# Attention scores with the 64-row rotary product in two row tiles of TensorE, and the mask added by VectorE

## The edit

The mask rows leave the products. The rotary product contracts 64 rows, and alternates from bank to bank between partitions 0 to 63 and 64 to 127; for this the rotary queries and keys are copied by DMA to the upper partitions. The order within a unit alternates, so that six rotary products of two units follow one another, then six products of 128 rows, with the spread (or other small work) of an odd unit between its two kinds. The mask, one value for each 256 keys, is added by VectorE in the instruction that copies the scores. The queue that later transposes issues ten more copies per layer.

```diff
@@ -157,6 +158,12 @@
     return u // 16, u // 4 % 4, (u // 16) * 4 + u % 4
 
 
+def rotary_rows(u, c):
+
+
+    return slice(0, 64) if (u + c) % 2 else slice(64, 128)
+
+
 def pool_terms(j, g):
 
 
...
@@ -593,20 +603,42 @@
                             banks.turn = (6 - sum(s[0] in TILE_STEPS for s in steps[steps.index(step):])) % 8
                         small_tile(l, step)
 
-            def scores(l, u):
+            def nope(l, u, first):
+
                 _, h, t = unit(u)
                 for c in range(3):
-                    b, free = banks.take(("S", l, u, c), bank=3 * (u % 2) + c)
-                    for s, v in at("pe", free, ("kn out", l, h, c), ("qn out", l, h, t // 4)):
-                        e.wait_ge(s, v)
-                    e.matmul(psG[b], qnT[h][:, t * 128:(t + 1) * 128], knT[h][:, c * 512:(c + 1) * 512],
-                             start=True, stop=False)
-                    for s, v in at("pe", ("ctxk", l) if c == 0 else ("kr bf", l, c - 1), "poolconst",
-                                   ("qr out", l, h, t // 4)):
-                        e.wait_ge(s, v)
-                    ins = e.matmul(psG[b], qrT[h][0:68, t * 128:(t + 1) * 128], krall[0:68, c * 512:(c + 1) * 512],
-                                   start=False, stop=True)
-                ins.then_inc(sig("pe_s", ("S", l, u)), 1)
+                    b = banks.of["S", l, u, c]
+                    for s, v in at("pe", free_of["S", l, u, c], ("kn out", l, h, c), ("qn out", l, h, t // 4)):
+                        e.wait_ge(s, v)
+                    ins = e.matmul(psG[b], qnT[h][:, t * 128:(t + 1) * 128], knT[h][:, c * 512:(c + 1) * 512],
+                                   start=first, stop=not first)
+                return ins
+
+            def rotary(l, u, first):
+
+                _, h, t = unit(u)
+                for c in range(3):
+                    rows = rotary_rows(u, c)
+                    copied = rows.start == 64
+                    for s, v in at("pe", free_of["S", l, u, c], ("ctxk", l) if c == 0 else ("kr bf", l, c - 1),
+                                   ("kr both", l, c - 1) if c and copied else None,
+                                   ("qr both" if copied else "qr out", l, h, t // 4)):
+                        e.wait_ge(s, v)
+                    ins = e.matmul(psG[banks.of["S", l, u, c]], qrT[h][rows, t * 128:(t + 1) * 128],
+                                   krall[rows, c * 512:(c + 1) * 512], start=first, stop=not first)
+                return ins
+
+            def scores(l, u, between):
+                for c in range(3):
+                    _, free_of["S", l, u, c] = banks.take(("S", l, u, c), bank=3 * (u % 2) + c)
+                if u % 2 == 0:
+                    rotary(l, u, True)
+                    nope(l, u, False).then_inc(sig("pe_s", ("S", l, u)), 1)
+                    between()
+                else:
+                    nope(l, u, True)
+                    between()
+                    rotary(l, u, False).then_inc(sig("pe_s", ("S", l, u)), 1)
 
             def spread(l, p):
 
...
@@ -672,15 +704,17 @@
                 ins.then_inc(sig("pe_stat", ("st", DEPTH, "q", q)), 1)
 
             def attention(l):
-                for s in range(NU):
-                    scores(l, s)
+                def between(s):
 
                     for i in {2: (0, 1), 3: (2, 3), 4: (4, 5), 5: (6,)}.get(s, ()):
                         ramp_piece(l, i)
+                    if s >= 5 and s % 2 == 1:
+                        spread(l, (s - 5) // 2)
+
+                for s in range(NU):
+                    scores(l, s, functools.partial(between, s))
                     if s >= 6 and s % 2 == 0:
                         values(l, (s - 6) // 2)
-                    if s >= 5 and s % 2 == 1:
-                        spread(l, (s - 5) // 2)
 
 
                 banks.turn = 0
...
@@ -1181,8 +1215,12 @@
                 for s, v in at("dve", ("S", l, u), ("exp", l, u - 2) if u > 1 else ("conv", l, 1),
                                ("conv", l, 0)):
                     e.wait_ge(s, v)
-                e.tensor_scalar(out=ssb[u % 2], in0=psS[u % 2][:, :], scalar1=1.0, scalar2=None, op0=ALU.mult,
-                                op1=ALU.min, accum_out=lowest[:, u % 4:u % 4 + 1]).then_inc(
+                seq = unit(u)[2] // 2
+                mask = small["maskb"][:, seq * 6:(seq + 1) * 6].unsqueeze(2).broadcast_to([128, 6, 256])
+                e.tensor_tensor_reduce(out=ssb[u % 2].rearrange("p (a b) -> p a b", a=6),
+                                       in0=psS[u % 2][:, :].rearrange("p (a b) -> p a b", a=6), in1=mask, scale=1.0,
+                                       scalar=3.0e38, op0=ALU.add, op1=ALU.min,
+                                       accum_out=lowest[:, u % 4:u % 4 + 1]).then_inc(
                     sig("d_sc", ("Sc", l, u), *[("free", ("S", l, u, c)) for c in range(3)]), 1)
 
             def reciprocal(l, p):
...
@@ -1391,16 +1429,14 @@
             def load_kr(l):
                 for s, v in at("pool", ("S", l - 1, NU - 1) if l else None):
                     e.wait_ge(s, v)
-                e.dma_start(out=krall[0:64, 0:512], in_=dr["ctx_krT"][l, :, :]).then_inc(
-                    sig("ctxk%d" % l, ("ctxk", l), by=16), 16)
+                for rows in (slice(0, 64), slice(64, 128)):
+                    e.dma_start(out=krall[rows, 0:512], in_=dr["ctx_krT"][l, :, :]).then_inc(
+                        sig("ctxk%d" % l, ("ctxk", l), by=16), 16)
 
             def load_pool():
                 e.dma_start(out=poolA[:], in_=dr["poolA"][:]).then_inc(sig("poolA", "poolA", by=16), 16)
 
             def pool_consts():
-                for h in range(4):
-                    e.dma_start(out=qrT[h][64:68, :], in_=dr["maskq"][:, :]).then_inc(sig("constp", by=16), 16)
-                e.dma_start(out=krall[64:68, :], in_=dr["maskk"][:, :]).then_inc(sig("constp", by=16), 16)
                 e.dma_start(out=ident[:, :], in_=dr["ident"][:, :]).then_inc(sig("constp", by=16), 16)
                 for s, v in at("pool", "zero pw"):
                     e.wait_ge(s, v)
...
@@ -1539,6 +1575,18 @@
                         e.wait_ge(s, v)
                     e.dma_start(out=dr["ckvT_out"][l, i * 128:(i + 1) * 128, :], in_=ckvT[:, i, :]).then_inc(
                         sig("ckvo%d" % i, ("ckvo", l, i), by=16), 16)
+                for half in range(2):
+                    for s, v in at("sp", ("kr bf", l, half)):
+                        e.wait_ge(s, v)
+                    keys = slice(512 + half * 512, 1024 + half * 512)
+                    e.dma_start(out=krall[64:128, keys], in_=krall[0:64, keys]).then_inc(
+                        sig("kboth%d" % half, ("kr both", l, half), by=16), 16)
+                for h in range(4):
+                    for half in range(2):
+                        for s, v in at("sp", ("qr out", l, h, half)):
+                            e.wait_ge(s, v)
+                        e.dma_start(out=qrT[h][64:128, hsl(half)], in_=qrT[h][0:64, hsl(half)]).then_inc(
+                            sig("qboth%d" % (2 * h + half), ("qr both", l, h, half), by=16), 16)
                 for u in range(NU):
                     p = u // 2
 
...
@@ -1565,6 +1613,7 @@
 
     _, m = build_once({}, ["any"])
     nc, _ = build_once(dict(m.made), sorted(m.count))
+    mybir.codegen_inst_isa_subclasses(nc)
     return nc
 
 
...
@@ -1679,13 +1728,10 @@
             m["cvec"] = pvec(c_ctx)
             m["ctx_ckvT"] = np.zeros((DEPTH, 256, 512), np.float32)
             m["ctx_krT"] = np.zeros((DEPTH, 64, 512), np.float32)
-            seq = np.arange(T) // 256
-            mq = np.zeros((4, T), np.float32)
-            mq[seq, np.arange(T)] = 1.0
-            mk = np.full((4, NKEY), BIG, np.float32)
+            mb = np.full((128, 4, 6), BIG, np.float32)
             for j in range(4):
-                mk[j, 512 + np.where(seq == j)[0]] = 0.0
-            m["maskq"], m["maskk"] = mq, mk
+                mb[:, j, 2 + j] = 0.0
+            m["maskb"] = mb.reshape(128, 24)
             m["cs"] = cs_p
             m["poolA"] = blocks_p
             m["convfix"] = np.ones((128, 1), np.float32)
```

More of the change, by code:

```diff
@@ L1 @@
 import contextlib
+import functools
 import numpy as np
@@ L38 @@
 CONST_A = ("cvec", "b_modT", "g_normT")
-CONST_B = ("g_qT", "g_kvT", "pool_sT", "conv_wT", "g_finalT", "convfix")
+CONST_B = ("g_qT", "g_kvT", "pool_sT", "conv_wT", "g_finalT", "convfix", "maskb")
 RING_ORDER = {0: (1, 2, 0), 1: (0, 1, 2)}
@@ L227, in build_once @@
     din("xT", (D, T)); din("cvec", (128, 8)); din("ctx_ckvT", (DEPTH, 256, 512)); din("ctx_krT", (DEPTH, 64, 512))
-    din("maskq", (4, T)); din("maskk", (4, NKEY)); din("cs", (128, T)); din("poolA", (128, 2176))
+    din("maskb", (128, 24)); din("cs", (128, T)); din("poolA", (128, 2176))
     din("convfix", (128, 1)); din("ident", (128, 128))
@@ L264, in build_once @@
             ("g_qT", (128, DEPTH, 3)), ("g_kvT", (128, DEPTH, 2)), ("pool_sT", (128, DEPTH, 2)),
```

(8 more changed lines are left out.)

## The computation

```python
NOPE_DIM, ROPE_DIM, MLA_HEADS, DEPTH, PAST_LEN = 128, 64, 4, 2, 512

def mla_attention(q_nope, q_rope, k_nope, k_rope, v):
    def one(args):
        qn, qr = args
        s = (jnp.einsum('bqhd,bkhd->bhqk', qn, k_nope)
             + jnp.einsum('bqhr,bkr->bhqk', qr, k_rope)).astype(jnp.float32) * ATTN_SCALE
        p = jax.nn.softmax(s, axis=-1).astype(v.dtype)
        return jnp.einsum('bhqk,bkhd->bqhd', p, v)
...
def mixer_layer(...):
    h = rmsnorm(x, g_norm) * (1.0 + scale[:, None]) + shift[:, None]
    u = h @ w_in
    ...
    attn = mla_attention(q_nope, q_rope, k_nope, kr_all, v)
    ...
    mixed = jnp.concatenate([jax.nn.silu(g_mla) * attn, jax.nn.silu(g_pool) * pool,
                             jax.nn.silu(g_conv) * conv], axis=-1)
    y = x + gate[:, None] * (mixed @ w_out)
```

## Baseline

| | |
|---|---|
| time, median of 3 runs | 471.38 us (471.14 to 473.99) |
| span of the profiled execution, slowest core | 468.1 us (cores: 465.7 to 468.1) |
| PE (TensorE) busy | 427.6 us, 91% |
| DVE (VectorE) busy | 317.6 us, 68% |
| ACT (ScalarE) busy | 247.3 us, 53% |
| POOL (GpSimd) busy | 99.5 us, 21% |
| TensorE clock granted, mean of the cores | 0.979 to 0.985 |
| share of the chain that ended last, score lines | PE L607 7%, PE L602 7% |

### Profiler output for the unedited kernel

How to read it: one execution, slowest core, us unless ns; L and a number is a source line. 1 busy time by engine, 2 the same in 40 slices (tenths; PEclk the granted TensorE clock), 3 DMA queues, 4 the chain that set the end, 5 groups by cost and what they waited for, 6 DMA issues and landing times.

```text
span 468.1 us, 9174 instructions; the slowest of 8 cores (465.7 to 468.1 us)
## 1 busy us (share of the span) xinstructions
PE 427.6 (91%) x2947; PEld 235.4 (50%) x2996; DVE 317.6 (68%) x515; ACT 247.3 (53%) x385; POOL 99.5 (21%) x198
## 2 busy tenths in 40 slices
PE   0659989999999999999999899999999999999992
PEld 0224455645454566565554344644444556665581
DVE  1348407958766899986437617558776999985486
ACT  0810039441328888886336967131328878885452
POOL 0640020531614122224202000000504222221000
PEclk9979989999999999999999999999999999999997
DMA  6999999999499899999858964255381999999036
GB/s 204 222 166 172 173 186 163 161 189 152 84 152 166 143 176 214 168 184 179 140 91 151 149 128 91 35 145 82 59 153 25 189 191 178 196 172 159 1 129 232
DMA packets 118751, 69.66 MB, mean 149 GB/s; under 512 B 104220, under 2 KB 106908, under 8 KB 117040
## 3 DMA queue, kind: packets, MB, share of 16 engines
q0 software_dynamic: 11760, 32.29, 43.5%
q1 hardware_dynamic: 106512, 36.73, 39.9%
q10 hardware_dynamic: 432, 0.04, 0.1%
HBM read 69.35 MB, written 6.82 MB: 163 GB/s over the span
## 4 chain that ended last, share of the span: by engine, by line
PE 73%; DMA 14%; DVE 4%; issue 3%; ACT 3%; POOL 2%; SPq 1%; DVEq 0%; ACTq 0%; POOLq 0%
PE psS L479 17%; PE psO L628 9%; DMA ring<-w_in 9%; PE psS L641 8%; PE psS L607 7%; PE psS L602 7%; PE psO L479 4%; PE psS L557 3%; DMA xT_s<-xT 2%; DMA work<-work 2%; PE psS L523 2%; PE psS L335 2%; PE psS L549 2%; PE psO L509 1%; PE psS L509 1%
## 5 line engine op out<-in xcount | busy, mean ns | idle before, releaser
L1184 DVE TENSOR_SCALAR_CACHE_REDUCE work<-psS 128x1536 f32<-128x1536 f32 x64 | 111.9, 1755 | 17.2 <-ACT work L849 7.2
L479 PE MATMUL psS<-hT,ring 128*128 128x512 bf16 x430 | 102.2, 382 | 2.1 <-ACT hT L769 1.2
L849 ACT ACTIVATE work<-work,lowest 128x1536 bf16<-128x1536 f32 x52 | 81.4, 1567 | 2.9 <-DVE work L1184 2.6
L607 PE MATMUL psS<-krall,qrT 68*128 68x512 bf16 x192 | 72.9, 379 | 1.3 <-issue 0.5
L602 PE MATMUL psS<-knT,qnT 128*128 128x512 bf16 x176 | 66.7, 379 | 2.2 <-DVE work L1184 2.1
L479 PEld LDWEIGHTS psS<-hT,ring 128*128 128x128 bf16 x440 | 42.4, 98 | 51.9 <-issue 4.6
L628 PE MATMUL psO<-work,hT 128*128 128x256 bf16 x384 | 47.1, 272 | 0.8 <-DMA work<-work 0.7
L628 PEld LDWEIGHTS psO<-work,hT 128*128 128x128 bf16 x384 | 37.1, 97 | 13.3 <-issue 3.1
L641 PE MATMUL psS<-mixT,ring 128*128 128x512 bf16 x170 | 39.0, 379 | 0.4
L1430 POOL TENSOR_TENSOR work<-work,mixT 128x256 f32<-128x256 f32 x32 | 21.5, 671 | 76.7 <-ACT work L856 76.7
L806 ACT ACTIVATE mixT<-psS,bias 128x512 bf16<-128x512 f32 x13 | 8.5, 689 | 49.4 <-DVE bias L947 40.7
(11 more groups left out here) (198 smaller groups left out, 669.1 us busy)
## 6 DMA issues: line engine op xcount, KB each, us to landing
ring<-w_in POOLq DMA_DIRECT2D x9, 1024.0 KB, 13.5
work<-w_mod POOLq DMA_DIRECT2D x27, 256.0 KB, 9.4
xT_s<-xT SPq DMA_DIRECT2D x8, 512.0 KB, 11.3
ring<-w_out POOLq DMA_DIRECT2D x4, 1024.0 KB, 10.8
mslot<-w_mod POOLq DMA_DIRECT2D x13, 256.0 KB, 12.0
ring<-w_in POOLq DMA_DIRECT2D x4, 512.0 KB, 11.9
ckvT_out<-work SPq DMA_DIRECT2D x4, 512.0 KB, 5.3
yT<-xT_s SPq DMA_DIRECT2D x4, 512.0 KB, 2.9
```

Source lines behind the costliest of these rows:

```text
L479: ins = e.matmul(psG[b], slot[:, k * w + off:k * w + off + 128], hT[:, k, hsl(half)], start=(k == 0), stop=(k == 7))
L607: ins = e.matmul(psG[b], qrT[h][0:68, t * 128:(t + 1) * 128], krall[0:68, c * 512:(c + 1) * 512], start=False, stop=True)
L849: e.activation(out=prob[u % 5], in_=ssb[u % 2], func=AF.Exp, scale=-1.0, bias=lowest[:, u % 4:u % 4 + 1], accum_out=sums[:, u % 4:u % 4 + ...
L1184: e.tensor_scalar(out=ssb[u % 2], in0=psS[u % 2][:, :], scalar1=1.0, scalar2=None, op0=ALU.mult, op1=ALU.min, accum_out=lowest[:, u % 4:u ...
```

## A guess before measuring

TensorE was taken to set the pace in steady attention at 4.21 us a pair, with VectorE next at 3.85. A gain of 0.2 us over 32 pairs, 6.4 us, takes 471.4 to 465 us, range 459 to 475.

## Timing with the edit

Faster: a run takes 0.84% less time than it did.

The changed kernel takes 468.71 us (median of 4 runs, 467.9 to 469.74) where the kernel before took 471.75 beside it (471.14 to 473.99), so the medians lie 3.0 us apart. The ratio of the runs is 0.9916, with a 95% interval of 0.9886 to 0.9945: about 4 us less, at least 2.6 and at most 5.4. The span of the slowest core goes from 468.1 to 466.3 us.

A forecast was written before the change was run, and what follows sets the result against it.

The forecast's parts named there:

- The likeliest case named: Whole kernel: faster by over 1%, chance 0.53, against 0.22 for within 1% and 0.25 for slower by over 1%.
- TensorE's saving: Steady attention: six rotary products take 0.66 us, not 1.32; with 0.32 us added, TensorE needs about 3.87 us a pair.
- the passage: Entering or leaving the 64-row form on TensorE: 0.16 us each, 0.32 us for the two of a pair.
- VectorE's instruction: VectorE's score copy in attention: reading a second operand was expected to change nothing, at about one nanosecond an element.
- the way to the other side: VectorE's new reduce costs 0.25 us more a unit than the copy; a pair needs 4.35 us, the time is 476 us.
- 0.2 us a pair: Gain counted per attention pair, not 0.3, since rotary products wait for VectorE and VectorE waits for the exponential.
- VectorE's sum alone: VectorE's share of a steady pair, 3.85 us, as tight as TensorE; a pair can fall to 3.9 us at best.
- For 32 pairs that is 6.4 us: Both attentions: the 0.2 us gain counted for all 32 pairs, 6.4 us, taking 471.4 to 465.
- The copies to the upper partitions: Copies issued before attention; the prediction gave them nothing.

## Looking back

### Why the prediction was right in sign and too large in size

The change made the kernel 0.84% faster (ratio 0.9916, 0.9886 to 0.9945), 4 us of 471.75; the medians are 3.0 us apart. The prediction was 465 us from 471.4, 6.4 us less, with 459 to 475 as the range. The time of 468.71 lies inside it. The likeliest case named, over 1% faster with a chance of 0.53, didn't come; within 1%, given 0.22, did, though the interval reaches over 1%. A pair below is two units of scores with their twelve value products, 16 a layer and 32 in all.

**The main cause of the gain is that the rotary products run side by side in two row tiles.** With the same order and copies but all rotary products on partitions 0 to 63, the kernel took 475.48 us, 1.003 of the kernel before; side by side it is 0.9916. Six rotary products then take 0.75 us, and not 1.39. The Trainium skill, page "TensorE: Matmul & The Clock Gate", section "Part 3: Packing small matmuls — row/col tiling", says that products in different row groups of the array run at the same time. The trace agrees: 0.75 us for six on alternating rows, where the same six on one set of rows took 1.39.

**TensorE's saving: right in kind, too small in size.** The prediction took 0.66 us of products off a pair and added 0.32 us for two passages between the forms of 64 and 128 rows, 0.34 net. The traces give 0.47: the shortest full pair went from 4.15 to 3.68 us. The products saved what was forecast (4.33 us a pair on one set of rows, 3.68 side by side, 0.65 less), but the passage was overpriced, at 0.16 us. With 64-row products interleaved one by one with 128-row ones, and no row tiles, products stood 0.32 us apart for 0.217, so it costs 0.10, and the two of the changed order cost 0.18 (4.33 for 4.15). The Trainium skill, page "TensorEngine Tiling (Array Packing)", section "Key Properties", says that a change of the tiling mode drains TensorE. The traces fit that with 0.10 us at each passage; they show the time, and not the drain itself.

**VectorE's instruction: right in size, on a weak reading.** The new instruction was taken to cost what the copy did. It takes 1750 ns for 1755. The reason given was that a two-operand form of 512 columns (687 ns) and the copy of 1536 (1755 ns) both take about one nanosecond an element, but these are 1.34 and 1.14 ns. At 1.34 the new instruction would have taken 2.06 us, 0.31 us more than the copy. So these figures didn't rule out what the prediction named as the way to the other side, an instruction 0.25 us longer a unit and 476 us; that it didn't come was in part luck.

**0.2 us a pair: right where TensorE had set the pace.** In steady attention the pair fell from 4.28 to 4.09 us, 0.19. The prediction named one wait that came, the rotary products of the next unit waiting for VectorE in the middle of their run: the block of six lasts 1.32 us at times, and 0.82 without a wait. The other it named, VectorE waiting for the exponential, was the old kernel's (7.2 us); in the changed one ScalarE waits for VectorE (13.0 us), and VectorE for TensorE (7.2). The floor wasn't VectorE's sum alone, as the prediction had it. Two limits lie close together under the old one:
- The ring. The order that puts six rotary products together makes TensorE ask for the even unit's buffer right after the odd unit's last product. So TensorE's work on two units and VectorE's reading of two units follow one another in two pairs: 8.02 us, 4.01 a pair, though TensorE needs 3.68 and VectorE about 3.84 (8.02 less the 0.35 it was idle, halved). That the order makes the ring is read from the kernel and the timeline; no other order with row tiles was run. With transposes of half the columns the pair was 3.99 on all cores; with VectorE's instruction also cut from 1536 to 1280 columns it was 3.80.
- The transposes. With them halved the changed kernel took 0.9808 of the kernel before, and the pair 3.99 for 4.09. With VectorE's instruction shortened and the transposes whole, the pair stayed at 4.12. The prediction didn't name them. In that last kernel a transpose took 1.90 us to issue and the next came 0.17 later, 4.1 us for the two of a pair. The kernel before loses less to them: 0.9938 with them halved, 4.23 for 4.28.

Neither limit alone explains 4.09: shortening VectorE's work gains nothing while transposes are whole, and 0.19 us a pair once they are halved. Why an issue of a transpose at times takes far longer than its usual 1.7 us (up to 4.2) stays open; it was not tried.

**The step that failed is "For 32 pairs that is 6.4 us".** The 0.2 us was multiplied by every pair, but TensorE set the pace only in the steady part. Between the score instructions of units 8 and 28, ten pairs a layer, 1.88 us were gained in each layer. The first eight units, where value products are missing and TensorE had slack (busy for 7.0 to 7.1 of the 8 us from 149 to 157), gained 0.20 us (15.95 to 15.75), and the last three 0.07. Together 2.16 us a layer, 4.3 us in all and not 6.4: twenty pairs at 0.19 and little from the other twelve. In the profiled executions 1.3 of the 4.3 us went again in a later start of the first attention, which also comes without the change (150.3 us in a run of the kernel before with shorter transposes, on another chip, where 148.7 was the start before).

**The copies to the upper partitions, taken as free, are not seen to cost.** From the last score instruction of layer 0 to the first of layer 1 it is 143 us before and after. The first attention began at 150.9 us in a kernel without the copies (64-row products in the old order) and at 150.8 with them (all rotary products on one set of rows), on the same chip. All of the change but side-by-side running costs 0.3% together (ratio 1.003, 1.0007 to 1.0053); how that splits between order, passages and copies was not measured.

### What to carry to other kernels

Multiply a saving by the pairs or tiles that the relieved engine paces, not by all of them: find the ramp and the tail in the trace first. When the leader is relieved, don't take the next engine's busy sum as the floor; write down who hands which buffer to whom, since a new order can put two engines' work one after another, and list the queue behind them too. And test limits that lie close together both singly and together: alone, shortening VectorE's work seemed worthless.

### What the runs showed of the hardware

- A 68-row product between 128-row ones costs nothing (0.217 us apart), a 64-row one costs 0.10 us at each passage. Taking the four mask rows away from the product, with the mask added in VectorE's copy at the same 1.76 us, made the kernel 6.6% slower (505.41 us).
- Halving the bytes of a DMA transpose doesn't halve its issue: in the changed kernel the median in steady attention went from 1.7 to 1.2 us (the mean from 1.81 to 1.28), and the time from issue to landing from 4.3 to 2.8 us on the slowest core.
